# Merge through first up block: weights in half slots, last gates ahead, rows modulated on leaving the transposes

**Profile.** The page is one execution under the profiler, slowest core; times in us unless marked ns, Lnnn a source line. Parts: engine busy times, 40 slices in busy tenths (PEclk is TensorE's granted clock), DMA queues, the critical chain, the costliest instruction groups (busy, mean ns, idle before and its releaser), DMA issues.

```text
span 2823.5 us, 38712 instructions; the slowest of 8 cores (2810.2 to 2823.5 us)
## 1 busy us (share of the span) xinstructions
PE 2644.1 (94%) x14659; PEld 1405.8 (50%) x14904; DVE 1407.4 (50%) x2942; ACT 962.3 (34%) x1989; POOL 203.7 (7%) x320
## 2 busy tenths in 40 slices
PE   7888999998899989999998989999999999999798
PEld 2445444444555555555554445555555555444343
DVE  5778666567888882222214555555555555101103
ACT  4556455555233321111113344444444444101001
POOL 2234000000000000000000000000000000000000
PEclk9898999999999999999999999999999999999999
DMA  9983657554655456332347423333333333767968
GB/s 198 197 181 99 122 107 125 105 110 87 117 102 100 96 104 110 68 64 50 67 85 191 149 60 60 60 60 60 60 60 62 63 64 65 148 116 128 229 112 224
DMA packets 65905, 301.27 MB, mean 107 GB/s; under 512 B 6123, under 2 KB 22027, under 8 KB 36156
## 3 DMA queue, kind: packets, MB, share of 16 engines
q0 software_dynamic: 31536, 208.88, 43.5%
q1 hardware_dynamic: 34188, 89.91, 9.7%
HBM read 470.88 MB, written 36.75 MB: 180 GB/s over the span
## 4 chain that ended last, share of the span: by engine, by line
PE 79%; DVE 9%; DMA 5%; issue 3%; ACT 3%; DVEq 0%; SPq 0%; ACTq 0%; POOL 0%; POOLq 0%
PE pb L686 47%; PE pb L1235 11%; PE pb L902 10%; PE pb L1183 3%; DMA xg0x<-xmd 2%; PE pb L730 2%; PE pb L772 1%; PE pb L1088 1%; DMA ring<-wmg 1%; PE pb L1087 1%; DMA adec1x<-decb 1%; DMA ring<-wout 1%; PE pb L830 1%; PE pb L817 1%; DMA ring<-wdn 1%
## 5 line engine op out<-in xcount | busy, mean ns | idle before, releaser
L686 PE MATMUL pb<-h,ring 128*128 128x512 bf16 (+1 forms) x4141 | 763.3, 345 | 13.7 <-DVE h L1769 5.6
L686 PEld LDWEIGHTS pb<-h,ring 128*128 128x128 bf16 x4224 | 415.1, 98 | 361.1 <-issue 13.1
L686 PE MATMUL pb<-hT,ring 128*128 128x512 bf16 (+1 forms) x2252 | 425.7, 344 | 14.5 <-DVE mrowL L2126 7.1
L686 PEld LDWEIGHTS pb<-hT,ring 128*128 128x128 bf16 x2304 | 224.6, 98 | 199.8 <-issue 18.1
L902 PE MATMUL pb<-ring,hT 128*128 128x512 bf16 x1241 | 285.9, 382 | 4.6 <-ACT Gn L1406 1.4
L1235 PE MATMUL pb<-ring,actB 128*128 128x512 bf16 x979 | 223.4, 382 | 5.8 <-DMA ring<-wdn 4.8
L902 PEld LDWEIGHTS pb<-ring,hT 128*128 128x128 bf16 x1280 | 122.3, 99 | 144.9 <-issue 13.3
L2224 DVE TENSOR_TENSOR f<-pb,gf0x 128x512 f32<-128x512 f32 x32 | 21.9, 690 | 284.0 <-ACT f L1624 284.0
L1235 PEld LDWEIGHTS pb<-ring,actB 128*128 128x128 bf16 x1000 | 98.3, 98 | 125.1 <-issue 8.8
L1612 ACT ACTIVATE uraw<-pb 128x512 f32<-128x512 f32 (+1 forms) x264 | 137.3, 520 | 57.6 <-DVE ob L1969 26.7
L1183 PE MATMUL pb<-ring,merged 128*128 128x512 bf16 x625 | 141.4, 384 | 15.9 <-DMA ring<-wout 11.0
(11 more groups left out here) (404 smaller groups left out, 3575.0 us busy)
## 6 DMA issues: line engine op xcount, KB each, us to landing
ring<-wada POOLq DMA_DIRECT2D x48, 1024.0 KB, 11.1
ring<-wup POOLq DMA_DIRECT2D x44, 1024.0 KB, 8.3
ring<-wdn POOLq DMA_DIRECT2D x40, 1024.0 KB, 10.0
ring<-wqkvg POOLq DMA_DIRECT2D x16, 1024.0 KB, 15.3
ring<-wmg POOLq DMA_DIRECT2D x16, 1024.0 KB, 9.8
ring<-whyA POOLq DMA_DIRECT2D x8, 1024.0 KB, 18.2
ring<-wmb POOLq DMA_DIRECT2D x16, 512.0 KB, 11.7
ring<-wout POOLq DMA_DIRECT2D x8, 1024.0 KB, 15.7
```

Of the source, the lines that this page charges most:

```text
L686: last = self.pe.matmul(out, l, x, start=(i == 0), stop=(i == len(pairs) - 1))
```

**Starting point.**

| what | value |
|---|---|
| time, median of 3 runs | 2823.45 us (2822.45 to 2824.2) |
| span of the profiled execution, slowest core | 2823.5 us |
| its mean granted TensorE clock | 0.978 |
| TensorE busy, whole span | 2644.1 us, 94% |
| merge step n = 15 ends, first `wout` matmul | 1468.07 us |
| wait of TensorE for `wout` in tile 0 | 2.63 us at 1481.01, 8.38 us at 1491.28 |
| granted clock, 1478 to 1492 us, and 1492 to 1517 us | 0.79, 0.91 |
| last chain of the output projection ends, first matmul on `h2` | 1631.70 us |
| granted clock, 1642 to 1646 us, and 1662 to 1666 us | 0.63, 0.50 |
| first up block ends | 1665.86 us |
| from there a up half block takes | 9.08 us, without a wait |
| DMA share and rate, 1478 to 1492 us | 0.99, 211 GB/s |

**Task.**

```python
g_hy, g_ret = split(sigmoid(proj[..., o_gate:]), 2)
merged = g_hy * (y_hy @ w_br_hy) + g_ret * (y_ret @ w_br_ret)
m = merged @ w_out
x = x + gate_m * rmsnorm(m, g_post_m)
h = rmsnorm(x, g_pre_f) * (1.0 + scale_f) + shift_f     # scale and shift by channel
u = dwconv3(h @ ffn_w_up, ffn_conv)
```

**Change tried.** Merge weights: `wmg` pieces use slots 0 and 1, `wmb` pieces the half slots 12 and 13 (together the memory of slot 2), so slot 3 is free early and takes a piece of `wout`. In step 15 all gate chains come before all branch chains, and `wmg` slots are freed by the last gate. The loads of `x` for tiles 0 and 1 wait for the second chain of tile 0. Both transposes of tile ti-2 come behind the first chain of tile ti, with the banks swapped, and the copies out of them become eight modulating instructions of 128 columns each; the modulation by groups is gone. Group 2 of the first up block runs inside the second block.

```diff
-    plan("E", [2, 3], [merge[1], merge[3]])
-    plan("M", [4, 5, 6, 7], [("wout", i, 4096) for i in (4, 5, 6, 7)])
-    plan("M", [0, 2, 1, 3], merge[4:])
-    plan("M", [0, 2, 1, 3], [("wout", i, 4096) for i in (0, 1, 2, 3)])
+    plan("E", [12, 13], [merge[1], merge[3]])
+    plan("M", [0, 12, 1, 13], merge[4:8])
+    plan("M", [4, 5, 6, 7, 3], [("wout", i, 4096) for i in (4, 5, 6, 7, 0)])
+    plan("M", [0, 12, 1, 13], merge[8:])
+    plan("M", [0, 1, 2], [("wout", i, 4096) for i in (1, 2, 3)])
...
# TensorE, merge
+            if n == 15:
+                for g in range(3):
+                    gates(n, g, base ^ 4 * (g % 2), wg)
...
+                if 0 < n < 15:
+                    gates(n, g, b0, wg)
...
+                branches(n, g, b0, wb)
...
# TensorE, outp
-                if ti >= 2 and i < 2:
-                    self.x_tp(ti - 2, i, b0 + i)
+                if ti >= 2 and i == 0:
+                    self.x_tp(ti - 2, 0, b0 + 1)
+                    self.x_tp(ti - 2, 1, b0)
...
# TensorE, ups
-                q.wait_ge(*at("v_h2", g))
+                end = (3, 7, 9)[g]
+                q.wait_ge(*at("v_xe", "ffn", end))
+                q.wait_ge(*at("a_xe", "ffn", end))
...
             if j == 0:
                 mm(0, 0)
-                self.x_tp(8, 0, 2)
                 mm(1, 0)
-                self.x_tp(8, 1, 3)
+                self.x_tp(8, 0, 6)
+                self.x_tp(8, 1, 7)
                 mm(0, 1)
                 mm(1, 1)
-                self.x_tp(9, 0, 5)
-                self.x_tp(9, 1, 6)
-                mm(0, 2)
-                mm(1, 2)
+                self.x_tp(9, 0, 4)
+                self.x_tp(9, 1, 7)
+                late = mm
+            elif j == 1:
+                mm(0, 0)
+                mm(1, 0)
+                late(0, 2)
+                late(1, 2)
...
# ScalarE
     def x_tp(self, ti, b):
         m = self.m
-        self.act(m.h2[:, 8:16, ti * 128:(ti + 1) * 128], m.pbf[b].rearrange("p (k t) -> p k t", t=128), AF.Copy)...
+        s = 0 if ti < 8 else 1
+        self.q.wait_ge(*self.at("v_vec", 1, 1))
+        for k in range(8):
+            last = self.act(m.h2[:, 8 + k, ti * 128:(ti + 1) * 128], m.pbf[b][:, k * 128:(k + 1) * 128], AF.Identity, bias=m.modT[:, 56 + k, s:s + 1],
+                            scale=m.vec[:, 1, s, 8 + k:9 + k])...
...
# ScalarE, outp
                 if i == 1:
-                    if ti >= 2:
-                        self.x_tp(ti - 2, b0 + 1)
                     if ti >= 1:
                         self.x_next(ti - 1)
+                if i == 0 and ti >= 2:
+                    self.x_tp(ti - 2, b0)
...
# ScalarE, ups
-                self.x_tp(8, 3)
                 self.x_next(9)
-                self.x_tp(9, 6)
-                q.wait_ge(*at("v_h2", 2))
+                self.x_tp(8, 7)
+                self.x_tp(9, 7)
+                q.wait_ge(*at("v_xe", "ffn", 9))
+                q.wait_ge(*at("v_ra", 9, 1))
...
# VectorE
-        self.v.tensor_copy(m.h2[:, 0:8, ti * 128:(ti + 1) * 128], m.pbf[b].rearrange("p (k t) -> p k t", t=128))...
...
-    def h2_modulate(self, g, end):
...
+        for k in range(8):
+            last = self.v.tensor_scalar(m.h2[:, k, ti * 128:(ti + 1) * 128], m.pbf[b][:, k * 128:(k + 1) * 128], m.vec[:, 1, s, k:k + 1], m.modT[:, 48 + k, s:s + 1],
+                                        ALU.mult, ALU.add)...
...
# VectorE, outp
             if ti >= 2:
-                self.x_tp(ti - 2, b0)
+                self.x_tp(ti - 2, b0 + 1)
             if ti >= 1:
                 self.x_next(ti - 1)
-            if ti - 2 in (3, 7):
-                self.h2_modulate((ti - 2) // 4, ti - 2)
...
# GpSimd, merge
-            self.used("wmg", n, "p_bra", n, 2, 1)
-            self.used("wmb", n, "p_bra", n, 2, 1)
+            self.used("wmg", n, "p_gate", n, 2, 1)
+            if n < 14:
+                self.used("wmb", n, "p_bra", n, 2, 1)
+        self.room[2] = ("p_bra", 15, 2, 1)
+        self.fetch()
...
# SyncE, outp
-        q.wait_ge(*at("p_bra", 15, 2, 1))
+        q.wait_ge(*at("p_o", 0, 3))
         self.xtile(0)
         self.xtile(1)
```

More of the change, by code:

```diff
@@ L1136, in merge, with gates, branches @@
         pe, q, at, up, m = self.pe, self.q, self.at, self.up, self.m
-        par = 0
+        def gates(n, g, b0, wg):
+            c0, w = CG[g]
+            for i in range(2):
+                ps = self.bank(b0 + i)
+                self.chain(ps[:, 0:w], [(wg[:, kc, i * 128:(i + 1) * 128], m.hT[:, kc, c0:c0 + w]) for kc in range(16)]).then_inc(*up("p_gate", n, g, i))
+                self.free[b0 + i] = ("a_sg", n, g, i)
+        def branches(n, g, b0, wb):
+            c0, w = CG[g]
+            for i in range(2):
+                if n == 0:
+                    q.wait_ge(*at("a_yret", 7, 1))
+                    q.wait_ge(*at("v_yhy", 7))
+                ysrc = m.yretT if i else m.yhyT
+                wx = wb[:, i * 1024:(i + 1) * 1024].rearrange("p (k n) -> p k n", n=128)
+                ps = self.bank(b0 + 2 + i)
+                self.chain(ps[:, 0:w], [(wx[:, cc, :], ysrc[:, cc, c0:c0 + w]) for cc in range(8)]).then_inc(*up("p_bra", n, g, i))
+                self.free[b0 + 2 + i] = ("v_tm", n, g, i)
@@ L1138, in merge @@
         for n in range(16):
+            base = 4 * (n * 3 % 2)
             wg = self.weight("wmg", n)[:].rearrange("p (k n) -> p k n", n=256) if n else None
+            if n == 15:
+                for g in range(3):
+                    gates(n, g, base ^ 4 * (g % 2), wg)
             wb = None
[L1141 to L1157, removed]
@@ L1158, in merge @@
+            for g in range(3):
+                b0 = base ^ 4 * (g % 2)
+                if 0 < n < 15:
+                    gates(n, g, b0, wg)
+                if wb is None:
+                    wb = self.weight("wmb", n)
+                branches(n, g, b0, wb)
                 if n == 0 and g == 0:
@@ L1162, in merge @@
                     self.free[7] = ("a_vrow",)
-                par ^= 1
     def x_tp(self, ti, half, b):
@@ L1193, in ups, with mm @@
             bs = [(5 * j + i) % 8 for i in range(5)]
-            def mm(p, g):
+            def mm(p, g, j=j, wv=wv, bs=bs):
                 c0, n = CG[g]
@@ L1205, in ups @@
                 mm(0, 0)
-                self.x_tp(8, 0, 2)
                 mm(1, 0)
-                self.x_tp(8, 1, 3)
+                self.x_tp(8, 0, 6)
+                self.x_tp(8, 1, 7)
                 mm(0, 1)
                 mm(1, 1)
-                self.x_tp(9, 0, 5)
-                self.x_tp(9, 1, 6)
-                mm(0, 2)
-                mm(1, 2)
+                self.x_tp(9, 0, 4)
[6 more added lines that the diff above has]
+                late(1, 2)
+                for p, g in ((0, 1), (1, 1), (0, 2), (1, 2)):
+                    mm(p, g)
             else:
@@ L1567, in x_tp @@
         m = self.m
-        self.act(m.h2[:, 8:16, ti * 128:(ti + 1) * 128], m.pbf[b].rearrange("p (k t) -> p k t", t=128), AF.Copy)._wait_ge(
-            *self.at("p_xt", "ffn", ti, 1)).then_inc(*self.up("a_xe", "ffn", ti))
+        s = 0 if ti < 8 else 1
+        self.q.wait_ge(*self.at("v_vec", 1, 1))
+        for k in range(8):
+            last = self.act(m.h2[:, 8 + k, ti * 128:(ti + 1) * 128], m.pbf[b][:, k * 128:(k + 1) * 128], AF.Identity, bias=m.modT[:, 56 + k, s:s + 1],
+                            scale=m.vec[:, 1, s, 8 + k:9 + k])._wait_ge(*self.at("p_xt", "ffn", ti, 1))
+        last.then_inc(*self.up("a_xe", "ffn", ti))
     def outp(self):
@@ L2162, in x_tp @@
         m = self.m
-        self.v.tensor_copy(m.h2[:, 0:8, ti * 128:(ti + 1) * 128], m.pbf[b].rearrange("p (k t) -> p k t", t=128))._wait_ge(
-            *self.at("p_xt", "ffn", ti, 0)).then_inc(*self.up("v_xe", "ffn", ti))
-    def h2_modulate(self, g, end):
-        self.q.wait_ge(*self.at("a_xe", "ffn", end))
-        self.q.wait_ge(*self.at("v_xe", "ffn", end))
-        self.modulate(self.m.h2, g, 1, range(16)).then_inc(*self.up("v_h2", g))
+        s = 0 if ti < 8 else 1
+        for k in range(8):
+            last = self.v.tensor_scalar(m.h2[:, k, ti * 128:(ti + 1) * 128], m.pbf[b][:, k * 128:(k + 1) * 128], m.vec[:, 1, s, k:k + 1], m.modT[:, 48 + k, s:s + 1],
+                                        ALU.mult, ALU.add)._wait_ge(*self.at("p_xt", "ffn", ti, 0))
+        last.then_inc(*self.up("v_xe", "ffn", ti))
     def outp(self):
@@ L2198, in ups @@
             if j == 0:
-                self.x_tp(8, 2)
+                self.x_tp(8, 6)
                 self.x_next(9)
-                self.x_tp(9, 5)
-                self.h2_modulate(2, 9)
+                self.x_tp(9, 4)
             if j == 41:
@@ L2396, in hy_half @@
         if h == 15:
-            for s in (12, 13):
-                self.room.pop(s)
-            self.open("E", (2,), ("p_hy", 23, 2))
+            self.open("E")
     def merge(self):
```

**Estimate beforehand.** TensorE sets the end, and its few waits can be won: 31 us taken away less 21 us added, about 10 us faster, 2813 us, between 2805 and 2822, with chances of 0.70 faster, 0.18 within 0.2%, 0.12 slower.

**After the run.** The kernel needs nearly the same time, 0.48% more.

The changed kernel took 2838.2 us against 2824.18 us for the kernel before: a ratio of 1.0048 (95% interval 1.0033 to 1.0063), about 14 us slower. (Executions in which the cores of one die ran at a lower clock are left out of every ratio here.) The profiled execution spans 2837.1 us on core 4; that of before, 2823.5 us on core 2.

The account below looks back on a forecast made before the run.

Parts of the forecast that it names:

- 31 us of waits taken away: TensorE around the change: waits for wout and VectorE, shorter waits and lowered clock go, together about 31 us.
- 21 us of new ones: Output projection: TensorE waits for ScalarE's eviction, 17 us over tiles 2 to 9, and some 4 us longer in tile 2.
- the last piece of the output weights lands about 0.8 us late: Start of output projection: last wout piece about 0.8 us late, so about 10 of the 11.0 us wait go.
- the clock which fell behind that wait costs 3 us less: Behind the wout wait: the fallen clock costs about 3 us more, which goes (87 matmuls took 21.6 us, not 18.9).
- some 4 us: Output projection, tile 2: TensorE waits some 4 us longer, because x arrives later.
- at the other end, before and in the first up block, some 15 us go: Waits of 2.7 and 5.6 us for VectorE, some 2 us of shorter ones and the halved clock come to 15 us.
- The ends of the up block cost nothing further: Up block: its ends add no further cost to the new waits.
- TensorE waits about 2.2 us a tile for ScalarE: Output projection: eviction behind the square holds the third chain's bank; about 2.2 us, before 0.35; 17 us over tiles 2 to 9.
- 0.25 us an instruction: ScalarE's eviction in the output projection: eight instructions of 128 columns at 0.25 us each, by neighbouring starts.
- its fall as the rival: Output projection: each tile's wait lowers the clock, about 1.8 us per tile, 14 us over eight, 2828 us; slower: chance 0.12.

**Why the prediction was wrong.**

I had predicted 2813 us, about 10 us faster, as 31 us of waits taken away less 21 us of new ones. It came out about 14 us slower.

The main cause of the slowdown is the order of ScalarE's program in the output projection. The change puts the second transposed half into the bank of the third chain of a tile and evicts it with eight instructions behind a square that waits for the last residual of the tile before. TensorE waits 3.1 us for it in nearly every tile, 24.9 us over eight tiles, and the clock drops behind the wait in every second tile. With the eviction moved ahead of that square and nothing else changed, these waits and the drops behind them are gone, the projection takes 155.2 us instead of 187.6, and the kernel takes 2808.61 us, 0.9924 of the kernel before, measured again beside it at about 2827.6 us (interval 0.9893 to 0.9956). With that one placement put right, the change is therefore worth about 0.8%.

A tile with neither wait nor drop takes 14.71 us, and the ten tiles, without transposes in the first two, 145.2 (10 x 13.81 + 8 x 0.89). Against that:

| us | before | after | eviction ahead |
|---|---|---|---|
| output projection, first matmul to first matmul on `h2` | 163.6 | 187.6 | 155.2 |
| waits of TensorE named by the profile | 15.0 | 32.2 | 7.6 |
| what is left over 145.2, mostly lower clock | 3.4 | 10.2 | 2.4 |

Step by step:

- That the last piece of the output weights lands about 0.8 us late: right, 0.8 us, where 11.0 had been.
- That the clock which fell behind that wait costs 3 us less: it did, but the time was given back. TensorE reached tile 2 sooner and waited 6.1 us there for the normalised rows, which come from the first tile's `x`: it landed 27.1 us after the projection's start. Before, it had landed after about 26 us, and nothing waited for it, since TensorE itself was late by its 11.0 us of waits for `wout`. I had put it at "some 4 us", for the late issue of `x`. The size was near, the reason was not: with the loads of `x` issued at their old event again, `x` landed no sooner, 28.1 us after the start, and the kernel took 2842.26 us. In the changed kernel the profile puts the share of the DMA engines at 0.87 for the first half of that stretch and at 1.03 for the second.
- That at the other end, before and in the first up block, some 15 us go: right in the mechanism. The two waits for VectorE are gone; from the first matmul on `h2` to the end of the second up block TensorE took 40.4 us and not 52.5, so 12.1 were won. "The ends of the up block cost nothing further" was wrong by 3.0 us (0.9 of it as before): TensorE ran ahead of ScalarE's evictions and waited for two banks.
- That TensorE waits about 2.2 us a tile for ScalarE: the mechanism was right, to the chain of residual, square, eviction and bank. The size of the eviction was not. I took 0.25 us an instruction from 128-column evictions of before, which read one operand of a value per partition, the scale. The new ones read two, scale and bias, and go at 2.90/8 = 0.36 us: 0.9 us more a tile, 24.9 us in all instead of 17. (Their input is bf16 and not f32, so the operands are the likely reason and not a tested one.) "ScalarE: Activation LUTs" of the Trainium skill, under "What ACT_TABLE_LOAD costs", states 186 ns + 0.833 ns for each element of a row, and 93 ns more for each such operand; that makes an estimate of 479 ns for one instruction of the new form, and the trace agrees, with a median of 471.
- The step that failed most: I let the clock stand at full behind the new waits and kept its fall as the rival, at 1.8 us a tile and 2828 us with a chance of 0.12. It came, at 1.7 us in four of the tiles from 3 on, and behind the 6.1 us wait in tile 2 as well: most of the 10.2 us in the row above, instead of none. In the kernel before, a wait of 2.57 us had left the clock full and one of 2.7 us had been followed by 0.63; from two such rows I should have given the fall nearly even odds for waits of 2 to 3 us.

Sum of the errors: 8 (length of the eviction), 10 (clock), 2 (tile 2), 3 (up block) make 23. That is about the gap between the 10 us faster that was forecast and the 12 us slower that the trace shows from the first matmul of the output projection to the end of the second up block (216.1 us before, 228.0 after).

The forecast of a small gain was the difference of two large sums, each right in kind; the range was far narrower than the uncertainty of its larger term.

With the transposes back in their old places and banks, and still the longer evictions, the changed kernel came to a ratio of 0.9982 to the kernel before (13.5 us of waits, now for VectorE); with plain copies and the modulation by groups in the new places and banks, to 0.9969 (11.2 us). So neither the longer evictions nor the new banks alone made it slower than before; the two together did, with the clock on top. Which part of the gain comes from the merge's last step and which from the late third group was not tried one by one; the evidence is the trace alone, in which the stretch from the first matmul on `h2` to the end of the second up block fell from 52.5 to 40.4 us.

**What to carry to other kernels.**

An instruction that frees a bank must be placed by when its input is ready, ahead of anything on its engine that waits for something later: here the same 2.9 us cost 24.9 us of TensorE behind a waiting square and nothing in the idle time in front of it. Price an eviction by a row with the same operands, scale and bias included, and not only the same size. And where a change leaves a wait of 2 to 3 us in each turn of a matmul loop, count the clock's fall as a likely term, not as a remote rival.

**What the runs showed of the hardware.**

On the slowest core of the changed kernel the granted clock fell in every second tile, with waits that were the same in all of them: 3.10 us in tiles of 18.0 us at full clock and in tiles of 19.7 us at 0.91 alike. Which tiles it hit differed from core to core, and on core 1 two in a row were hit. "TensorE: Matmul & The Clock Gate" of the Trainium skill describes, under "HAM oscillation — how this bites in real kernels", a loop whose DMA waits are longer than the matmuls between them and whose clock falls in every turn; here, with 3.1 us of wait beside 14.8 us of matmuls, it mostly fell in every second one. The length of a wait alone did not decide it either: no tile slowed down behind eight waits of 1.5 to 2.1 us with the transposes in their old places and banks, or behind one of 2.57 us with plain copies, yet with the eviction moved ahead of the square a wait of 2.05 us in the second up block was followed by this (stretch, length, busy PE, granted clock, DMA share, GB/s):

```profile
1659.80:1663.00 3.20, 3.20 (x16) 0.52 0.00 0
```

With the transposes in their old places and banks the clock was at 0.50 behind the same wait (2.04 us); in the changed kernel the same wait (2.05 us) left it at 1.00.

An activation of 128 elements a row with a scale and a bias of one value per partition took 0.36 us start to start, against 0.25 with such a scale alone, though their input also differs (bf16 and f32), and the two were not set against each other. VectorE did the same work, a multiply and an add on 128 elements a row, at 0.26 us.
